# Delta rule: running decays as rows through DRAM, one load per head, and scaled queries after the first level

### What is the reference?

```python
gc = jnp.cumsum(g, axis=-1)
diff = gc[..., :, None] - gc[..., None, :]
decay = jnp.where(lower, jnp.exp(jnp.where(lower, diff, 0.0)), 0.0)
kb = k * beta[..., None]
a_mat = jnp.where(strict, jnp.einsum('nbhid,nbhjd->nbhij', kb, k) * decay, 0.0)
t_mat = lax.linalg.triangular_solve(a_mat, eye, left_side=True, lower=True, unit_diagonal=True)
u = t_mat @ (v * beta[..., None])
w = t_mat @ (kb * jnp.exp(gc)[..., None])
qk = jnp.where(lower, jnp.einsum('nbhid,nbhjd->nbhij', q, k) * decay, 0.0)
# per chunk
v_new = ui - wi @ state
o = (qi * jnp.exp(gci)[..., None]) @ state + qki @ v_new
state = state * jnp.exp(g_last)[..., None] + jnp.einsum('bhcd,bhce->bhde', ki * jnp.exp(g_last - gci)[..., None], v_new)
```

### What does the change do?

The running decays `gc_col` (128 tokens by 4 chunks by 8 heads) are transposed once to 32 rows of 128, copied to SBUF and stored to a scratch tensor in DRAM. For each head one DMA on ScalarE's queue loads four of these rows to all 128 partitions (`decay_row`, two buffers), two heads ahead. VectorE's age operations and ScalarE's exponential `grow` read `decay_row` in place of bank 2, and TensorE spreads `beta` alone. The exponential of the age is taken ahead of `grow`. The scaled queries `qe` are formed behind the first level and `qkd`. TensorE waits for `oln_done` (bank 3 read) ahead of the spreading and for `on_done` (bank 2 read) ahead of the transposes of `Um`.

```diff
--- before.py
+++ after.py
@@ -167,6 +167,7 @@
         stat_bank = bank[7]
 
         bias_dram = nc.dram_tensor("bias_scratch", [BIAS_COLS, RW], F32, kind="Internal").ap()
+        decay_dram = nc.dram_tensor("decay_scratch", [NB * C_HEADS, P], F32, kind="Internal").ap()
 
 
         raw_loaded = [sem(f"raw_loaded{s}") for s in range(2)]
@@ -211,6 +212,8 @@
         csq_done, csum_done, cln_done, crs_done = sem("csq_done"), sem("csum_done"), sem("cln_done"), sem("crs_done")
         qkn_done, rows_spread, age_done = sem("qkn_done"), sem("rows_spread"), sem("age_done")
         decay_done, grow_done = sem("decay_done"), sem("grow_done")
+        decays_turned, decays_saved = sem("decays_turned"), sem("decays_saved")
+        decays_copied, decay_loaded = sem("decays_copied"), [sem("decay_loaded_0"), sem("decay_loaded_1")]
         kk_done, kv_turned, kv_scaled = sem("kk_done"), sem("kv_turned"), sem("kv_scaled")
         level0_done, qkd_done = sem("level0_done"), sem("qkd_done")
         at_raw, at_done, atl_done = sem("at_raw"), sem("at_done"), sem("atl_done")
@@ -315,6 +318,7 @@
         v_beta, k_beta, k_dec, wt = four(), four(), four(), four()
         vn = [part(P) for _ in range(2)]
         state = part(P)
+        decay_row = [four() for _ in range(2)]
         m_decay, m_past = cmask[:, 0, :], cmask[:, 1, :]
         m_level = [cmask[:, 2 + k, :] for k in range(LEVELS)]
 
@@ -1044,9 +1048,23 @@
                 nc.scalar.activation(flat(k_decay), flat(k_decay), ACT.Exp).then_inc(col_exp, 1)
                 nc.scalar.activation(beta_col, gate_cols[:, :, 0:C_HEADS], ACT.Tanh, scale=0.5).then_inc(gate_exp, 1)
                 c_tanh(i, [(0, 0)])
+                act.wait_ge(decays_turned, 1)
+                decays = grow.rearrange("p c n -> p (c n)")[0:NB * C_HEADS, 0:P]
+                nc.scalar.activation(decays, bank[5][0:NB * C_HEADS, 0:P], ACT.Copy).then_inc(decays_copied, 1)
+                act.wait_ge(decays_copied, 1)
+                act.dma_start(decay_dram, decays).then_inc(decays_saved, 16)
                 round_ahead(n1)
                 c_tanh(i, [(0, 1), (0, 2)])
                 act.preload_act_table_set("natural_log_exp_and_others")
+
+                def load_decays(h):
+
+                    src = bass.AP(decay_dram.tensor, h * P, [[0, P], [C_HEADS * P, NB], [1, P]])
+                    act.dma_start(decay_row[h % 2], src).then_inc(decay_loaded[h % 2], 16)
+
+                act.wait_ge(decays_saved, 16)
+                for h in range(2):
+                    load_decays(h)
 
                 def squares(h):
 
@@ -1072,10 +1090,12 @@
                 round_ahead(n1 + 1)
                 for h in range(C_HEADS):
                     nxt = h + 1 < C_HEADS
-                    act.wait_ge(rows_spread, h + 1)
-                    nc.scalar.activation(grow, bk4(2), ACT.Exp).then_inc(grow_done, 1)
                     act.wait_ge(age_done, h + 1)
                     nc.scalar.activation(decay, decay, ACT.Exp).then_inc(decay_done, 1)
+                    nc.scalar.activation(grow, decay_row[h % 2], ACT.Exp).then_inc(grow_done, 1)
+                    if h + 2 < C_HEADS:
+                        act.wait_ge(grow_done, h + 1)
+                        load_decays(h + 2)
                     act.wait_ge(t_turned, h + 1)
                     nc.scalar.activation(Tm, bk4(2), ACT.Copy).then_inc(t_init, 1)
                     for k in range(1, LEVELS):
@@ -1543,17 +1563,16 @@
                 keys_scaled(0)
                 for h in range(C_HEADS):
                     nxt = h + 1 < C_HEADS
-                    dve.wait_ge(grow_done, h + 1)
+                    dve.wait_ge(decay_loaded[h % 2], 16 * (h // 2 + 1))
                     for c in range(NB):
-                        ins = nc.vector.scalar_tensor_tensor(decay[:, c, :], bk4(2)[:, c, :], gc_col[:, c, h:h + 1],
+                        ins = nc.vector.scalar_tensor_tensor(decay[:, c, :], decay_row[h % 2][:, c, :], gc_col[:, c, h:h + 1],
                                                              m_decay, ALU.subtract, ALU.add)
                     ins.then_inc(age_done, 1)
-                    dve.wait_ge(qkn_done, h + 1)
-                    nc.vector.tensor_tensor(qe, qn, grow, ALU.mult)
                     dve.wait_ge(kk_done, h + 1)
                     dve.wait_ge(decay_done, h + 1)
                     nc.vector.tensor_tensor(at, bk4(6), decay, ALU.mult).then_inc(at_raw, 1)
                     dve.wait_ge(at_raw, h + 1)
+                    dve.wait_ge(rows_spread, h + 1)
                     nc.vector.tensor_tensor(at, at, bk4(3), ALU.mult).then_inc(at_done, 1)
                     dve.wait_ge(at_done, h + 1)
                     nc.vector.tensor_tensor(Um, at, m_level[0].unsqueeze(1).to_broadcast([P, NB, P]),
@@ -1562,6 +1581,8 @@
                     nc.vector.tensor_tensor(Um, ident.unsqueeze(1).to_broadcast([P, NB, P]), Um,
                                             ALU.subtract).then_inc(u_done, 1)
                     nc.vector.tensor_tensor(qkd, bk4(7), decay, ALU.mult).then_inc(qkd_done, 1)
+                    dve.wait_ge(grow_done, h + 1)
+                    nc.vector.tensor_tensor(qe, qn, grow, ALU.mult)
                     if nxt:
                         c_copy(i, h + 1, 0)
                     for k in range(1, LEVELS):
@@ -2079,7 +2100,10 @@
                 pe.wait_ge(gates_ready, 1)
                 nc.tensor.matmul(bank[3][:, 0:32], m_past, flat(gr), start=True, stop=True)
                 nc.tensor.matmul(bank[4][:, 0:32], ones, flat(gr), start=True, stop=True).then_inc(gates_summed, 1)
-                fill(0, 34, 96)
+                fill(0, 34, 44)
+                pe.wait_ge(cols_copied, 1)
+                nc.tensor.transpose(bank[5][0:NB * C_HEADS, 0:P], flat(gc_col), ident).then_inc(decays_turned, 1)
+                fill(0, 44, 96)
 
                 def norm_sums(h):
                     for k in range(2):
@@ -2116,16 +2140,16 @@
                         filled[0] = to
 
                     if h:
-                        pe.wait_ge(on_done, h)
+                        pe.wait_ge(oln_done, h)
                     else:
-                        pe.wait_ge(cols_copied, 1)
                         pe.wait_ge(gates_ready, 2)
-                    for k, col in ((2, gc_col), (3, beta_col)):
-                        for c in range(NB):
-                            mm = nc.tensor.matmul(bk4(k)[:, c, :], col[:, c, h:h + 1].to_broadcast([P, P]), ident, start=True,
-                                                  stop=True)
+                    for c in range(NB):
+                        mm = nc.tensor.matmul(bk4(3)[:, c, :], beta_col[:, c, h:h + 1].to_broadcast([P, P]), ident, start=True,
+                                              stop=True)
                     mm.then_inc(rows_spread, 1)
                     filler(FILL["rows"])
+                    if h:
+                        pe.wait_ge(on_done, h)
                     pe.wait_ge(u_done, 7 * h + 1)
                     for c in range(NB):
                         mm = nc.tensor.transpose(bk4(2)[:, c, :], Um[:, c, :], ident)
```

### Where does the old version spend its time?

One profiled execution on the slowest core, in us unless ns is written; L12 is line 12 of the kernel. 1 busy time (PEld: TensorE's weight loads), 2 busy tenths in 40 slices (PEclk: granted clock), 3 DMA queues, 4 the chain that ended last, 5 costly groups with the idle time before them and its releaser, 6 DMA issues.

```text
span 2869.5 us, 37353 instructions
## 1 busy us (share of the span) xinstructions
PE 2763.4 (96%) x14674; PEld 2201.5 (77%) x14674; DVE 1009.7 (35%) x1900; ACT 1095.4 (38%) x1641; POOL 1386.6 (48%) x1073
## 2 busy tenths in 40 slices
PE   7999899999989999999899998999999999899999
PEld 5977678888756788887677776888887977688887
DVE  3035431113485512214566664311122044522112
ACT  4255442224446523324334434422334355533221
POOL 3467544445455355444343442545445466544443
PEclk8999999999999999999999999999999999999999
DMA  4331122333422132324111110232323322123232
GB/s 123 94 83 52 45 89 89 102 102 88 103 44 75 59 100 92 100 90 111 45 45 45 35 55 16 88 98 94 101 88 95 96 66 67 45 89 98 92 102 73
DMA packets 271884, 227.81 MB, mean 79 GB/s; under 512 B 29205, under 2 KB 259349, under 8 KB 271749
## 3 DMA queue, kind: packets, MB, share of 16 engines
q1 hardware_dynamic: 260880, 216.29, 24.8%
q10 hardware_dynamic: 10868, 9.66, 1.4%
HBM read 223.62 MB, written 2.30 MB: 79 GB/s over the span
## 4 chain that ended last, share of the span: by engine, by line
PE 87%; DVE 6%; ACT 3%; POOL 2%; issue 1%; DMA 0%; ACTq 0%; DVEq 0%; POOLq 0%
PE bank L1764 49%; PE bank L1673 17%; PE bank L1825 5%; PE bank L2051 2%; PE bank L1800 2%; PE bank L2142 2%; POOL w_lo L556 1%; PE bank L1718 1%; PE bank L1876 1%; PE bank L1892 1%; POOL arena L579 1%; PE bank L2090 1%; PE bank L1978 1%; PE bank L1862 1%; PE bank L1906 1%
## 5 line engine op out<-in xcount | busy, mean ns | idle before, releaser
L556 POOL TENSOR_TENSOR w_lo<-raw,w_hi 128x512 fp32r<-128x512 f32 x808 | 1068.6, 1352 | 1216.2 <-ACT w_hi L699 1216.2
L699 ACT ACTIVATE w_hi<-raw 128x2048 fp32r<-128x2048 f32 x202 | 385.5, 1908 | 458.0 <-PE bank L1764 423.3
L1764 PE MATMUL bank<-h_hi,w_hi 128*128 128x512 f32 x1024 | 400.8, 391 | 0.0
L1764 PE MATMUL bank<-h_hi,w_lo 128*128 128x512 f32 x1024 | 398.4, 389 | 0.0
L1764 PE MATMUL bank<-h_lo,w_hi 128*128 128x512 f32 x1024 | 398.4, 389 | 0.0
L1764 PE MATMUL bank<-g_hi,w_hi 128*128 128x512 f32 x1024 | 398.3, 389 | 0.0
L1764 PE MATMUL bank<-g_lo,w_hi 128*128 128x512 f32 x1024 | 398.3, 389 | 0.0
L1764 PE MATMUL bank<-g_hi,w_lo 128*128 128x512 f32 x1024 | 398.3, 389 | 0.0
L1673 PE MATMUL bank<-h_hi,w_hi 128*128 128x512 f32 x776 | 325.1, 419 | 7.2 <-POOL w_lo L556 7.2
L1673 PE MATMUL bank<-h_lo,w_hi 128*128 128x512 f32 x776 | 316.7, 408 | 0.0
L1673 PE MATMUL bank<-h_hi,w_lo 128*128 128x512 f32 x776 | 313.7, 404 | 0.0
(11 more groups left out here) (253 smaller groups left out, 3851.2 us busy)
## 6 DMA issues: line engine op xcount, KB each, us to landing
raw<-in_mlp_w SPq DMA_DIRECT2D x128, 1024.0 KB, 5.2
raw<-in_a_w_in SPq DMA_DIRECT2D x48, 512.0 KB, 5.1
raw<-in_c_w_in SPq DMA_DIRECT2D x32, 512.0 KB, 5.4
raw<-in_a_w_in SPq DMA_DIRECT2D x12, 1024.0 KB, 5.1
raw<-in_b_w_in SPq DMA_DIRECT2D x18, 256.0 KB, 4.2
raw<-in_a_w_out SPq DMA_DIRECT2D x4, 1024.0 KB, 4.9
raw<-in_b_w_in SPq DMA_DIRECT2D x4, 1024.0 KB, 5.4
arena<-bias_scratch ACTq DMA_DIRECT2D x16, 256.0 KB, 3.4
```

Source lines behind the costliest of these rows:

```text
L556: ins = nc.gpsimd.tensor_tensor(w_lo[s][:, k, :], raw[s][:, k, :], w_hi[s][:, k, :].bitcast(F32), ALU.subtract)
L699: nc.scalar.activation(w_hi[s][:], raw[s][:], ACT.Copy).then_inc(w_hi_done, 1)
L1764: mm = nc.tensor.matmul(lin_bank[j][:], w[s][:, c, P * j:P * j + P], a[:, c, :], start=c + z == 0, stop=c == CT - 1 and z == 2)
```

### How fast was the old version?

| | us |
|---|---|
| median of 3 runs | 2868.02 |
| range of the runs | 2866.92 to 2870.99 |
| profiled execution | 2871.3 |
| its span | 2869.5 |
| PE busy | 2763.4 (96%) |
| DVE busy | 1009.7 (35%) |
| ACT busy | 1095.4 (38%) |
| POOL busy | 1386.6 (48%) |

### What happened to the run time?

New time over old: 1.0088, so slower.

The kernel became slower: 2895.36 us (median of 4 runs, 2892.69 to 2896.52) against 2868.74 us (median of 4 runs, 2866.92 to 2870.99), ratio 1.0088, 95% interval 1.0076 to 1.01. The two profiled executions took 2871.3 us before and 2892.69 us after, with spans of 2869.5 and 2890.5 us.

The account below looks back on a forecast made before the run. The prediction took TensorE to bound the kernel; 2.8 us in each of seven heads (19.6 us), less 0.9 us in head 0, plus 0.4 us for DMA issues, gave 19 us more: 2887 us, range 2865 to 2893 us.

Parts of the forecast that it names:

- The direction and its mechanism: Slower by over 0.2%, chance 0.60: at head starts, age operations with both operands in SBUF alternate with GpSimd's split.
- the chain's growth: VectorE's chain before TensorE's first-level transposes: age about 3.3 us later, net 2.8 us in each of seven heads, 19.6 us.
- The rival that would have ended near 2864 us: Age operations: VectorE waits once and keeps its turn for all four, or GpSimd does not interfere; no separate chance given.
- The 0.5 us: Scaled queries leave VectorE's chain at the head's start; they had held the next product back some 0.5 us.
- The step that failed: TensorE's longer wait at head starts entered the sum as 2.8 us in each of seven heads, with no clock term.
- TensorE's saved work: Eight of sixteen row-spreading matmul records leave each head, about 0.9 us; only head 0 keeps it, seven heads wait longer.
- The new DMA issues at the start: New DMA issues on ScalarE before the first squares, ahead of head 0: 0.4 us added.

### Why was the prediction right in direction and wrong in size?

The prediction was slower, 2887 us, with a range up to 2893 us; measured were 2895.36 us against 2868.74 us before. The direction and its mechanism held; the chain's growth was sized too large, the cost of TensorE's clock was missing, and 5 us between the medians and the profiled pair stay open.

**Main cause, forecast and shown.** The change moved one operand of the four age operations (running decay of the column less that of the row) from PSUM to SBUF, so that both lie in SBUF, at a moment when GpSimd splits a weight chunk. Each such operation then waits for the GpSimd operation under way, and GpSimd gets its turn again behind it: the four took 0.78, 1.38, 1.38 and 0.34 us, 3.64 us in all against 1.11 us. TensorE, which bounds the kernel, waits at each head's start for the chain that these operations stand in: 3.72 us in place of 0.70 us. With the operand put back in PSUM, TensorE spreading it again, and the store, the loads and the new orders of the change kept, the kernel took 2865.91 us. With the operand in SBUF and the rest of the change undone but the store and the loads it took 2890.53 us. With the change whole and GpSimd's split moved away from these operations, they took 1.13 us and the kernel 2861.61 us. The Trainium skill (SBUF — State Buffer, section "SBUF: two separate sides") says of the SBUF ports that VectorE and GpSimd share that they are "an exclusive lock, not a bandwidth split", held for a whole instruction, and that a VectorE operation with two SBUF inputs takes part in it against a GpSimd operation that reads SBUF. The traces agree: 1.38 us beside GpSimd, 0.34 us without it, and no slowing of the age (1.11 us) while its operand was in PSUM.

**Whether VectorE keeps its turn.** The rival that would have ended near 2864 us was that VectorE waits once and then runs all four. It does not: three of the four waited, although the program has no wait between them.

**Size of the chain's growth: too large by a quarter.** The prediction had the age end 3.3 us later, from pieces of 1.25 us, and, less 0.5 us for the queries taken out, 2.8 us a head. The age took 2.5 us more: the first operation waited 0.44 us and the next two 1.04 us each. The 0.5 us were right: with the operand in PSUM and the queries still out of the chain TensorE waited 0.22 us in place of 0.70 us. So the chain grew by 2.1 us: in seven heads 14.7 us and not 19.6 us.

**The step that failed: the sum had no term for TensorE's clock.** The prediction took the wait as lost time only. TensorE idled 3.72 us per head in place of 0.70 us, and in five of the six heads 1 to 6 it restarted at the lower of its two clock levels: the granted share over the next 4 us was 0.57 to 0.64 in place of 1.00. There a head took 54.1 us, where the other one, which waited as long but kept the full clock, took 52.6 us, so the clock costs 1.5 us a head, 7.5 us in the profiled execution. That it is the clock was shown by giving TensorE matmuls to run in the wait: the age stayed at 3.64 us, the granted share behind the wait was 1.00 in heads 1 to 7, each of heads 1 to 6 took 52.55 us, and the stretch from head 0 to the start of head 7 came out 8.0 us shorter. The time fell from 2895.36 to 2883.36 us; in the profiled executions 3.6 us of the difference stood ahead of head 0, where the two kernels do not differ. The row that should have warned was in the trace before: behind the last head's wait of 5.2 us the granted clock was 0.50. The Trainium skill (TensorE: Matmul & The Clock Gate, Part 1) says that "the default state is throttled, and activity releases the throttle"; the share of 0.50 behind that wait agrees.

**TensorE's saved work: right.** The change took half of the row-spreading matmuls away, about 0.9 us a head. Only head 0, where TensorE did not wait for the first level, gave it back: from its first scaled values to those of head 1 took 48.71 us in place of 49.59 us. In the other heads it only lengthened the wait.

**The new DMA issues at the start: not to be seen.** 0.4 us were added, from no row, for the stretch ahead of head 0. Head 0's first scaled values came 0.95 us earlier than before (1386.91 against 1387.86 us). But in the four kernels of the experiments, which have the same store and loads there, they came anywhere from 1383.30 to 1388.24 us, so one pair of traces shows neither the size nor the sign of so small a term.

The sum of the traces: 14.7 us of chain and 7.5 us of clock, less 0.9 us in head 0 and the 0.95 us ahead of it, is 20.4 us; the spans differ by 21.0 us. Against the prediction's terms that is 4.9 us less chain and 7.5 us more clock, 2.6 us more together, and the profiled execution took 2892.69 us, still inside the range. That the median fell outside it is in part the missing clock and in part something open. The medians differ by 26.6 us, 5 us more than the profiled pair (21.4 us), of which the one before (2871.3 us) was slower than the four timed ones and the one after (2892.69 us) the fastest of its four. Where the other executions stood apart from these two, no trace shows.

### What carries over to other kernels?

Before moving a VectorE operand from PSUM to SBUF to save TensorE work, look at what GpSimd runs at that moment. While GpSimd has operations queued, count one of them as waiting for each VectorE operation, not for each group: splitting the work into small operations multiplies the wait. Saved TensorE work is worth nothing where TensorE already waits, and a wait that grows can also cost the clock behind it, so both the length of the wait and the granted clock after it belong in the sum. Reordering the other engine can be the cheapest cure: with one GpSimd split moved, this change went from 0.9% slower to 0.26% faster than the kernel before, though how much the kernel before would gain from the same move was not measured.

### What did the runs show of the hardware?

- Six waits of TensorE of the same 3.72 us had different ends: one restarted at a granted share of 1.00, five at 0.57 to 0.64. With shorter waits of 2.7 us, in the kernel with only the operand's place changed, it was again five heads that took 53.8 to 54.1 us and one, with a share of 1.00, that took 52.50 us. Length alone did not decide it in these rows.
- Matmuls of 128x512 whose results nobody reads, fourteen in the wait of each of heads 1 to 6 and 32 in the last, kept the granted share behind the wait at 1.00 and took 8.0 us out of the first seven heads, though the chain that TensorE waits for stayed as long.
- Operations of VectorE that follow each other without a wait do not keep GpSimd out between them, even at 0.34 us each: three of four waited, 0.44, 1.04 and 1.04 us.
